# U gathers of the whole tile, head by head, inside both routings

### What is the reference?

```python
def peer(x, w_query, sub_keys, expert_u, expert_v):
    ...
    def block(xi):
        qry = (xi @ w_query).reshape(PEER_BLOCK, PEER_HEADS, 2, PEER_HALF)
        s = jnp.einsum('thpc,pnc->thpn', qry, sub_keys, preferred_element_type=jnp.float32)
        s1, i1 = lax.top_k(s[:, :, 0], PEER_TOPK)
        s2, i2 = lax.top_k(s[:, :, 1], PEER_TOPK)
        ...
        top_s, pos = lax.top_k(cand, PEER_TOPK)
        idx = jnp.take_along_axis(cidx, pos, axis=-1)
        gate = jax.nn.softmax(top_s, axis=-1)
        hid = jax.nn.gelu(jnp.einsum('td,thkd->thk', xi, expert_u[idx], ...), approximate=False)
        return jnp.einsum('thk,thkd->td', (gate * hid).astype(xi.dtype), expert_v[idx])
```

### Which lines change?

The stream is made after FIRST's heads. The routing of FIRST takes 16 items, and the quotas of LATER's phases become 296, 32, 4 and 36: again 384 before `rest_of_experts`. In both routings the first items of the group's whole tile may be gathered as soon as the head that they belong to has its indices (`stream.known` rises head by head). The order of the items changes: the V items of the samples' two groups, which stood ahead of the cut, come after the U items of LATER's two dense sets; so of the 384 items 32 are now U items of LATER. Buffers are laid out anew to make room (`packed` holds the turned mix of both groups and later the second token tile and second sum; the work tiles of `rest_of_experts` lie in buffers that are no longer read). Cut to its core:

```diff
@@ -231,35 +231,41 @@
         keep(ctx, "raw_kept", [P, HEADS, 3, CONV - 1])
 
         keep(ctx, "xnT_later", [P, KT, LATER.cols])
-        with ExitStack() as first:
-            keep(first, "const_first", [P, width - lasting])
-            keep(first, "logf_past", [P, PAGES, HEADS])
-            keep(first, "pages", [P, PAGES], I32)
-            mem["gathering"] = False
-            front(nc, ins, outs, mem, scr, FIRST, None, NONE)
-        stream = Stream(nc, ctx, ins, outs, mem, scr)
-        mem["gathering"] = True
-        front(nc, ins, outs, mem, scr, LATER, stream, OVERLAP)
+        keep(ctx, "packed", [P, KT * LATER.cols])
+
+        def stream_of():
+            return Stream(nc, ctx, ins, outs, mem, scr)
+
+        mem["gathering"] = False
+        stream = front(nc, ins, outs, mem, scr, FIRST, stream_of, width - lasting)
+        front(nc, ins, outs, mem, scr, LATER, lambda: stream, 0)
         rest_of_experts(nc, ins, mem, scr, stream)
 
 
-def front(nc, ins, outs, mem, scr, group, stream, quotas):
-    with ExitStack() as tokens:
-        mem["mixT"] = tokens.enter_context(nc.sbuf_tensor(f"mixT_{group.tag}", [P, KT, group.cols], F32))
-        with ExitStack() as normed:
-            if group.samples:
-                mem["xnT"] = normed.enter_context(nc.sbuf_tensor("xnT_first", [P, KT, group.cols], F32))
-                norm_and_gates(nc, ins, outs, mem, scr, ALL)
-            else:
-                mem["xnT"] = mem["xnT_later"]
-            heads(nc, ins, outs, mem, scr, group, stream, quotas["heads"])
-        with ExitStack() as rows:
-            mem["gain"] = rows.enter_context(nc.sbuf_tensor(f"gain_{group.tag}", [P, D], F32))
-            mem["hres"] = rows.enter_context(nc.sbuf_tensor(f"hres_{group.tag}", [P, group.n, D], F32))
-            mix_out(nc, ins, mem, scr, group, stream, quotas["out"])
-            mem["xiT"] = mem["mixT"]
-            ffn_norm(nc, ins, outs, mem, scr, group, stream, quotas["ffn"])
-        route(nc, ins, mem, scr, group, stream, quotas["route"])
+def front(nc, ins, outs, mem, scr, group, stream_of, extra):
+    quotas = QUOTAS[group.tag]
+    mem["mixT"] = mem["packed"][:, 0:KT * group.cols].rearrange("p (k t) -> p k t", k=KT)
+    before = None if group.samples else stream_of()
+    with ExitStack() as normed:
+        if group.samples:
+            mem["const_first"] = normed.enter_context(nc.sbuf_tensor("const_first", [P, extra], F32))
+            mem["logf_past"] = normed.enter_context(nc.sbuf_tensor("logf_past", [P, PAGES, HEADS], F32))
+            mem["pages"] = normed.enter_context(nc.sbuf_tensor("pages", [P, PAGES], I32))
+            mem["xnT"] = normed.enter_context(nc.sbuf_tensor("xnT_first", [P, KT, group.cols], F32))
+            norm_and_gates(nc, ins, outs, mem, scr, ALL)
+        else:
+            mem["xnT"] = mem["xnT_later"]
+        heads(nc, ins, outs, mem, scr, group, before, quotas["heads"])
+    stream = before or stream_of()
+    with ExitStack() as rows:
+        mem["gain"] = rows.enter_context(nc.sbuf_tensor(f"gain_{group.tag}", [P, D], F32))
+        mem["hres"] = rows.enter_context(nc.sbuf_tensor(f"hres_{group.tag}", [P, group.n, D], F32))
+        mix_out(nc, ins, mem, scr, group, before, quotas["out"])
+        mem["xiT"] = mem["mixT"]
+        ffn_norm(nc, ins, outs, mem, scr, group, before, quotas["ffn"])
+    mem["gathering"] = True
+    route(nc, ins, mem, scr, group, stream, quotas["route"])
+    return stream
 
 
-NONE = {"heads": 0, "out": 0, "ffn": 0, "route": 0}
-OVERLAP = {"heads": 304, "out": 44, "ffn": 8, "route": 28}
+QUOTAS = {"a": {"heads": 0, "out": 0, "ffn": 0, "route": 16}, "b": {"heads": 296, "out": 32, "ffn": 4, "route": 36}}
...
-        self.place_run(0, self.cut)
-        self.known = len(self.order)
-        self.place_run(self.cut, self.groups)
+        self.order, self.place, self.weighed_at, self.weighings = [], {}, {}, {}
+        self.place_all()
+        self.known = 0
         self.items = len(self.order)
...
-        self.wide_wt = [sb("wide_wt", [P, HEADS * TOPK])]
+        self.wide_wt = [mem["S_kept"][:, 6, :], sb("wide_wt", [P, HEADS * TOPK])[:]]
...
-    def place_run(self, first, end):
-
-        for turn in range(first, end + 2):
-            us = [(0, turn, k) for k in range(TOPK)] if turn < end else []
-            given = turn - 2 >= first and self.set_of[turn - 2].dense is None
-            vs = [(1, turn - 2, k) for k in range(TOPK)] if given else []
-            if given:
-                self.weighed_at.setdefault(len(self.order), []).append(turn - 2)
+    def place_all(self):
+
+        waiting = []
+        for now in range(self.groups + 2):
+            turn = now if now < self.groups else None
+            if now >= 2 and self.set_of[now - 2].dense is None:
+                self.weighed_at.setdefault(len(self.order), []).append(now - 2)
+            us = [(0, turn, k) for k in range(TOPK)] if turn is not None else []
+            dense = turn is not None and self.set_of[turn].dense is not None
+            held = turn is not None and self.set_of[turn].group is LATER and dense
+            g = waiting.pop(0) if waiting and not held and (turn is None or waiting[0] <= turn - 2) else None
+            vs = [(1, g, k) for k in range(TOPK)] if g is not None else []
             both = [item for pair in zip(us, vs) for item in pair] if us and vs else us + vs
             for item in both:
                 self.place[item] = len(self.order)
                 self.order.append(item)
-            if us and self.set_of[turn].dense is not None:
+            if dense:
                 self.weighed_at.setdefault(len(self.order) + 4, []).append(turn)
+            elif turn is not None:
+                waiting.append(turn)
 
     def u_item(self, g, k):
         return self.place[0, g, k]
...
@@ -1807,14 +1817,13 @@
     def more(self, ctx):
 
         sb = ctx.enter_context
-        self.xi2 = sb(self.nc.sbuf_tensor("ex_xi2", [P, D], F32))
-        self.wide_wt.insert(0, sb(self.nc.sbuf_tensor("ex_wide_wt2", [P, HEADS * TOPK], F32)))
+        self.xi2, self.y2 = (self.mem["packed"][:, i * D:(i + 1) * D] for i in range(2))
 
     def tokens(self, s):
         return self.xi2 if s.second else self.xi
 
     def sum_of(self, s):
-        return self.y
+        return self.y2 if self.late(s) else self.y
 
     def tokens_before(self, s):
 
@@ -1822,7 +1831,11 @@
 
     def sums_before(self, s):
 
-        return next((r for r in reversed(self.sets[:self.sets.index(s)]) if r.dense is None), None)
+        return next((r for r in reversed(self.sets[:self.sets.index(s)]) if r.dense is None and self.late(r) == self.late(s)), None)
+
+    def late(self, s):
+
+        return s.group is FIRST and s.first > 0
 
     def last_u(self, s):
         return self.u_item(s.end - 1, TOPK - 1)
...
-            wt = self.wide_wt[s.dense if len(self.wide_wt) > 1 else 0][:, at:at + TOPK]
+            wt = self.wide_wt[s.dense][:, at:at + TOPK]
         self.nc.vector.tensor_tensor(wt, self.act[:, g % 2, :], self.gates(s, g), ALU.mult).then_inc(self.sem["weighed"], 1)
-        dve.wait_ge(self.sem["weighed"], g + 1)
+        self.weighings[g] = len(self.weighings) + 1
+        dve.wait_ge(self.sem["weighed"], self.weighings[g])
 
...
     def __init__(self, stream, quota, steps, ahead=0):
         self.stream, self.first = stream, stream.taken if stream else 0
         self.end = min(self.first + quota, stream.items) if stream else 0
-        self.steps, self.ahead = steps, min(ahead, self.end - self.first)
+        self.steps, self.ahead, self.late = steps, min(ahead, self.end - self.first), None
 
     def at(self, step):
         if step == 0:
             return self.first
+        if self.late is not None:
+
+            begin = self.steps // 4
+            if step <= begin:
+                return self.first + self.late
+            return self.first + self.late + (self.end - self.first - self.late) * (step - begin) // (self.steps - begin)
         return self.first + self.ahead + (self.end - self.first - self.ahead) * step // self.steps
 
     def take(self, dve, step):
...
+    if stream:
+        share.late = stream.known - share.first
...
                 order = Counter(pool, sem["pool_order"], h, 10)
+                if stream and h >= 2:
+                    pool.wait_ge(sem["indexed"], h - 1)
+                    stream.known = stream.u_item((stream.cut if group is LATER else 0) + h - 1, 0)
                 share.gather_to(pool, h * PARTS + 3)
                 pool.wait_ge(sem["marked"], h + 1)
                 pool.wait_ge(sem["tabled"], h + 1)
@@ -2428,11 +2453,9 @@
                 nc.gpsimd.tensor_tensor(B.pick[:, h % 2, 0:T].unsqueeze(3), hot[0][:, :, :, 0:1], hot[0][:, :, :, 1:2], ALU.add
                                         ).then_inc(sem["picked"], 1)
                 order.close()
+            pool.wait_ge(sem["indexed"], HEADS)
```

(40 more changed lines are left out.)

### Where does the old version spend its time?

The page is one execution under the profiler, slowest core; times in us unless marked ns, Lnnn a source line. Parts: engine busy times, 40 slices in busy tenths (PEclk is TensorE's granted clock), DMA queues, the critical chain, the costliest instruction groups (busy, mean ns, idle before and its releaser), DMA issues. The chain is left out here.

```text
span 4271.9 us, 40765 instructions
## 1 busy us (share of the span) xinstructions
PE 3365.5 (79%) x14471; PEld 2616.6 (61%) x14471; DVE 2772.4 (65%) x4327; ACT 683.8 (16%) x1807; POOL 1587.5 (37%) x1091
## 2 busy tenths in 40 slices
PE   5999999989979999998949784000237999999994
PEld 5888888878856667666637563000136766666663
DVE  2233333320679999998986788699899655555655
ACT  1222222310112222223210011000124000000000
POOL 1000110100245555553563444588763322223222
PEclk7999999979989999999959897555555999999997
DMA  3766666648879999999999972899998999999997
GB/s 88 238 207 207 203 204 205 200 148 290 259 304 407 397 394 389 389 393 371 390 381 391 386 269 93 350 422 422 383 379 298 383 421 422 421 422 422 422 421 286
DMA packets 435530, 1396.72 MB, mean 327 GB/s; under 512 B 37188, under 2 KB 283608, under 8 KB 285264
## 3 DMA queue, kind: packets, MB, share of 16 engines
q0 software_dynamic: 125040, 890.66, 52.1%
q1 hardware_dynamic: 297616, 402.79, 27.3%
q10 hardware_dynamic: 12672, 100.67, 6.0%
HBM read 1258.98 MB, written 134.87 MB: 326 GB/s over the span
## 5 line engine op out<-in xcount | busy, mean ns | idle before, releaser
L1948 DVE CUSTOM_DVE_ANT_0 ex_ring<-ex_ring,ex_xi 128x2048 f32<-128x2048 f32 x544 | 1240.1, 2288 | 295.0 <-DMA ex_ring<-in_peer_u_dram,idx_all 205.3
L1899 POOL DMA_INDIRECT ex_ring<-in_peer_u_dram,idx_all x384 | 620.0, 1614 | 580.0 <-DVE ex_hid L1948 507.5
L1961 DVE SCALAR_TENSOR_TENSOR ex_y<-ex_ring,ex_wt,ex_y 128x2048 f32<-128x2048 f32 x285 | 677.9, 2379 | 233.3 <-DMA ex_ring<-in_peer_v_dram,idx_all 223.5
L879 PE MATMUL heads_b_pj<-xnT_later,lead 128*128 128x304 f32 x2048 | 595.6, 428 | 26.9 <-PEq L289 20.6
L1899 POOL DMA_INDIRECT ex_ring<-in_peer_v_dram,idx_all x256 | 397.4, 1552 | 571.9 <-DVE ex_y L1961 501.9
L2642 PE MATMUL rest_acc<-lead,rest_wide_act 128*128 128x512 f32 x1024 | 450.6, 598 | 6.6 <-DMA lead<-in_peer_v_dram 5.7
L879 PEld LDWEIGHTS heads_b_pj<-xnT_later,lead 128*128 128x128 f32 x2048 | 371.6, 194 | 134.5 <-issue 27.3
L2642 PE MATMUL rest_acc<-xnT_later,rest_wide_act 128*128 128x512 f32 x1024 | 444.7, 592 | 0.0
L2642 PEld LDWEIGHTS rest_acc<-lead,rest_wide_act 128*128 128x128 f32 x1024 | 304.2, 297 | 147.9 <-DMA lead<-in_peer_v_dram 7.1
L2642 PEld LDWEIGHTS rest_acc<-xnT_later,rest_wide_act 128*128 128x128 f32 x1024 | 302.1, 295 | 137.3
L1899 POOL DMA_INDIRECT ex_ring<-in_peer_u_dram,ex_idx_s x160 | 296.5, 1853 | 209.1 <-DVE ex_hid L1948 163.1
(11 more groups left out here) (594 smaller groups left out, 4621.7 us busy)
## 6 DMA issues: line engine op xcount, KB each, us to landing
lead<-w_scratch SPq DMA_DIRECT2D x64, 1024.0 KB, 9.2
lead<-in_peer_v_dram SPq DMA_DIRECT2D x64, 1024.0 KB, 9.1
xnT_later<-in_peer_v_dram SPq DMA_DIRECT2D x64, 1024.0 KB, 9.0
heads_a_w<-in_w_in_dram SPq DMA_DIRECT2D x38, 1024.0 KB, 6.1
w_scratch<-heads_a_w ACTq DMA_DIRECT2D x38, 1024.0 KB, 4.6
lead<-in_w_in_dram SPq DMA_DIRECT2D x26, 1024.0 KB, 6.2
w_scratch<-lead ACTq DMA_DIRECT2D x26, 1024.0 KB, 4.4
out_a_w<-in_w_out_dram SPq DMA_DIRECT2D x7, 2048.0 KB, 14.0
```

The costliest lines, as they stand in the source:

```text
L879: last = nc.tensor.matmul(pj[j % PJ][:, 0:N], slot(j)[:, k, :], xnT[:, k, :], start=(k == 0), stop=(k == KT - 1))
L1899: pool.indirect_dma_start(self.ring[:, i % RING, :], None, self.tables[which], bass.IndirectOffsetOnAxis(ap=self.index(s, g, k), axis=0)). ...
L1948: nc.vector.tensor_tensor_reduce(ring, ring, self.tokens(s)[:], 1.0, 0.0, ALU.mult, ALU.add, self.hid[:, g % 2, k:k + 1]).then_inc(self.se ...
L1961: nc.vector.scalar_tensor_tensor(y, ring, wt, y, ALU.mult, ALU.add).then_inc(self.sem["consumed"], 1)
```

### How long did it take before?

| what | before |
|---|---|
| time of the profiled execution | 4273.7 us |
| span of its profile | 4271.9 us |
| PE busy | 3365.5 us (79%) |
| DVE busy | 2772.4 us (65%) |
| POOL busy | 1587.5 us (37%) |
| HBM read and written | 1258.98 MB and 134.87 MB, 326 GB/s over the span |
| U items: indirect DMAs (POOL) | 384 + 160 issues |
| U items taken (DVE) | 1240.1 us busy in 544 |
| V items taken (DVE, the line of the sums) | 677.9 us busy in 285 |
| dense V matmuls (PE) | 450.6 us + 444.7 us busy |

### What happened to the run time?

About level: a run takes 0.49% more time than it did.

The changed kernel takes 4292.62 us (median of 5 runs, 4287.83 to 4300.73); the kernel before, run beside it, 4273.72 us (5 runs, 4266.88 to 4278.01). The ratio is 1.0049, 95% interval 1.0035 to 1.0064: slower by 19 us in the medians. The profiled execution took 4290.73 us.

The account below looks back on a forecast made before the run. It took gather traffic to bound the kernel from LATER's heads on, except in the routings. Terms: 20 - 12 - 17 - 3 - 9 + 18 - 15 - 18 = -36 us, about 4231 us, between 4190 and 4275.

Parts of the forecast that it names:

- holes: Both routings: engines partly idle, FIRST's VectorE at 23.79 of 30 us, LATER's DMA in its second half; gathers fit there.
- 38 us forecast: Both routings: forecast lengthening, 20 us for FIRST's and 18 us for LATER's.
- the 74 forecast: Other phases: forecast gains of 12 and 17 us in LATER's heads, 3 projection, 9 norm, 15 and 18 in the rest.
- LATER's routing gets 8 more, 18 us of VectorE: LATER's routing: 8 more items lengthen it by 18 us of VectorE work.
- the way to a slower kernel: FIRST's routing stretches 40 us, LATER's 30 us, heads give back nothing with TensorE busy; about 4290 us; slower had chance 0.12.
- FIRST's routing gets 16 items ... its own DMA share is already 0.93, so I add 20 us: FIRST's routing: 16 items, 37 us of VectorE, lengthen it by only 20 us.
- 12 us back in the heads: Start of LATER's heads: the ring is already full, where the DMA share was 0.32, saving 12 us.
- The heads 29 us shorter with the full ring: LATER's heads: 12 us saved by the ring full at their start, 17 us by 8 items fewer.
- the norm 9: LATER's norm: 4 items fewer save 9 us.
- the output projection 3: LATER's output projection: 12 items fewer save only 3 us, since TensorE is full there.
- the 15 us of the shorter refill: Rest of the experts: LATER's routing ends with a full ring, so the refill after it shrinks by 15 us.
- the 18 us of the dense product: End of the rest: the dense product starts some 80 us earlier, no longer holding back the last items; saves 18 us.

### Why was the prediction wrong?

The prediction was 4231 us, from 36 us of gain; the kernel came out 19 us slower than the one before, at 4292.62 us. The main cause is that the routings were no holes. The items put there made the two routings 91.7 us longer, against 38 us forecast, while the other phases gave back 79.5 us, close to the 74 forecast. In LATER's routing VectorE was the engine that set the pace, with 186.36 us of work in 214.7 us; in FIRST's the gathers slowed the query weights that TensorE needs. What turned a balance into a loss was the point at which VectorE begins with the new items: with that moved from a routing's head 2 to its head 3, and nothing else, the kernel took 4276.96 us, 1.0007 of the kernel before (0.9997 to 1.0017), and LATER's routing fell from 260.0 to 243.5 us.

Point by point:

- *"LATER's routing gets 8 more, 18 us of VectorE"*: this term failed; it measured 45.3 us. The 18 us count work alone and not where it stands. Before, the 28 items were spread over all 8 heads, with 12 due by the end of head 1, where VectorE otherwise waits for scores. Now 32 of the 36 need indices of this very routing and fall into its last 6 heads. VectorE was 15.2 us longer busy, near the 18; it idled 14.92 us before the first of these items, whose rows were not there yet, and 15.2 us more for scores (17.5 against 2.3). Both waits stood at nothing in the sum; the first is named only in the way to a slower kernel. With 4 items instead of 36 the routing took 171.4 us: an item costs 2.77 us as the change places them, 2.25 us with the start in head 3 ((243.5 - 171.4) / 32), and by the same reckoning some 1.80 us before ((214.7 - 171.4) / 24, an estimate, as it sets two kernels against each other). That VectorE's work bounds this routing is shown: with its reductions cut to 64 columns the routing fell from 260.0 to 197.0 us.
- *"FIRST's routing gets 16 items ... its own DMA share is already 0.93, so I add 20 us"*: this term failed too; it measured 46.4 us. The DMA share was read, but the price of the traffic, 2.5 us an item and 40 us for 16, stands only in the way to a slower kernel and not in the sum. The 6 gathers that fill the ring ahead were put at nothing here, while the full ring was counted as 12 us back in the heads: with no item taken and these 6 alone the routing took 156.9 us, 14.5 more than before. With VectorE's cost of the 16 items cut away it still took 175.6 us, 33.2 more than before. Beside the gathers a load of query weights took 16.7 us to land instead of 8.2 (medians). VectorE's wait of 9.88 us for the first gather held up ScalarE, which copies the queries for TensorE and issues the stores that free the weight buffers. TensorE, which the stretch read from the kernel before shows busy for 29.96 of 30 us, waited 19.2 us for those copies and 7.0 us for weights. With the start in head 3 it waited 3.5 and 19.7 us, and the routing was 2.0 us shorter; how the 46.4 us divide between the two causes stays open. With its 16 items given to the heads instead, the whole took 4295.88 us, so this part neither pays nor loses.
- *The heads 29 us shorter with the full ring, the norm 9, the output projection 3*: 35.2 and 7.3 us shorter, and 0.8 us longer. (The 17 us for 8 items fewer in the heads are a little under both prices given, 18 us at 2.29 and 20 us at 2.5.) The reading that TensorE fills the projection was right: it took 176.6 us with 44 items and 177.5 us with 32. The change took 12 items from a phase that carried them for nothing. That the heads' time goes by the number of items is not safe: when the 12 went back into the projection, the heads, with 284 in place of 296, grew from 982.8 to 1002.7 us and the whole took 4308.10 us. Why is open.
- *The rest: same traffic, a dense product that starts some 80 us earlier and no longer holds the end, 33 us*: the size came nearly true, 37.8 us, and the trace fits the mechanism; no run parts the 15 us of the shorter refill from the 18 us of the dense product. The dense product began 553.5 us after the routing instead of 662.9, took 888.6 us instead of 891.0, and ended 116 us before the last VectorE instruction instead of 42. The gathers set the end: the DMA moved 421 to 422 GB/s there. The Trainium skill, "HBM Reference", section "Specifications (TRN2)", puts a core that streams alone at about 425 GB/s, bounded by its 16 DMA engines; by that, the trace agrees.
- *The stated way to a slower kernel, 4290 us*: its total came true, and so did its first two steps, both routings stretching by 46 and 45 us (40 and 30 were named). Its third, that the heads give back nothing, did not. It was judged too unlikely.

Behind both misses stands one step: the idle time of one engine was taken for room. In FIRST's routing it was VectorE's, where the DMA was already 0.74 busy, with the weights that TensorE needed in its traffic. In LATER's it was the DMA's: a gather brings its VectorE instruction with it, and VectorE was the bound in all of that routing of the kernel before, not only in its second half (busy for 20.5 to 22.6 of each 25 us until the last 15); the DMA moved nothing only in about the last 40 of its 215 us. With those 32 items taken in the rest instead, the routing was 88.6 us shorter and the rest 79.2 us longer. So filling that DMA gap won no time as the change does it. Begun in head 3, the 32 items cost the routing 72.1 us (243.5 - 171.4), some 7 us less than in the rest: by this estimate across runs, that is what the gap was worth.

### What carries over to other kernels?

Before work is moved into a gap of one engine, price it on every engine that it occupies in that phase; a gather costs its 2.5 us of traffic in one phase and its 2.3 us of VectorE in the other, and moving it between two such phases is a trade near zero. Work that depends on a phase's own results comes late in it: begin to consume it a stage after it is issued, or the in-order engine that needs it waits with everything behind it. Take the work to be moved from the phase that is paced by it, not from one that has been carrying it for free. And where an in-order engine waits, look at what else it was to issue: here ScalarE's wait delayed a store, and with it the next weights.

### What did the runs show of the hardware?

A U item and a lookup step of GpSimd slow each other where they meet. The kernel after, GpSimd and then VectorE:

```profile
1149.97 2.42 POOL L2441 TENSOR_TENSOR route_a_hot<-route_a_hot,route_a_table 128x544 f32<-128x544 f32 x2 [0.96 <-DVE route_a_hot L2416]
1152.46 3.22 POOL L2446 TENSOR_TENSOR route_a_hot<-route_a_hot 128x512 f32<-128x512 f32 x1
```
```profile
1151.45 3.08 DVE L1962 CUSTOM_DVE_ANT_0 ex_ring<-ex_ring,ex_xi 128x2048 f32<-128x2048 f32 x1 [0.19 <-DVEq L173]
```

The item takes 3.08 us instead of 2.29, and GpSimd's next step 3.22 us; in head 1, with no item beside it, that step took 1.28 us. The times fit turns rather than sharing: the item ends some 2.1 us after GpSimd's first pair, and GpSimd's next step ends 1.2 us after the item. The Trainium skill, "SBUF — State Buffer", section "SBUF: two separate sides", tells of a port pair that VectorE (with two SBUF inputs) and GpSimd hold in turn for a whole instruction; the trace agrees in these rows. At some 0.8 us or a little more for one item in most heads (6 of FIRST's 16 items took 3.08 us) it is a small part of the routings' 92 us.
